# Modulation sums by row products on VectorE, one load queue, and k's low weight parts made in pieces

**Profiler page.** One profiled execution on the slowest core, in us unless ns is written; L12 is line 12 of the kernel. 1 busy time (PEld: TensorE's weight loads), 2 busy tenths in 40 slices (PEclk: granted clock), 3 DMA queues, 4 the chain that ended last, 5 costly groups with the idle time before them and its releaser, 6 DMA issues.

```text
span 514.8 us, 8285 instructions; the slowest of 8 cores (507.0 to 514.8 us)
## 1 busy us (share of the span) xinstructions
PE 471.8 (92%) x3423; PEld 276.5 (54%) x3423; DVE 272.0 (53%) x552; ACT 160.0 (31%) x370; POOL 56.5 (11%) x62
## 2 busy tenths in 40 slices
PE   0488989999999999999999999999999999999993
PEld 0336765656666874343444445556773356677530
DVE  0429689767798964645475450037694433333313
ACT  3542234222542330422222230051124342333411
POOL 2000132201020200000001000004360000000000
PEclk9999899898999999989898988889899989999998
DMA  7999999993955899999999999999999999999800
GB/s 204 295 332 326 316 308 319 327 340 159 302 216 218 251 332 338 342 341 341 348 325 328 344 337 349 344 336 320 329 346 342 343 346 344 337 341 337 307 2 20
DMA packets 23002, 154.85 MB, mean 301 GB/s; under 512 B 2708, under 2 KB 3788, under 8 KB 4532
## 3 DMA queue, kind: packets, MB, share of 16 engines
q1 hardware_dynamic: 15280, 109.40, 62.7%
q0 software_dynamic: 5760, 41.95, 24.4%
q10 hardware_dynamic: 1924, 2.97, 2.2%
HBM read 154.03 MB, written 0.27 MB: 300 GB/s over the span
## 4 chain that ended last, share of the span: by engine, by line
PE 78%; DVE 8%; DMA 6%; issue 3%; POOL 2%; ACT 2%; DVEq 0%; SPq 0%; POOLq 0%; ACTq 0%
PE psum L1008 19%; PE psum L1203 11%; PE psum L1194 6%; PE psum L1252 6%; PE psum L899 4%; PE psum L900 4%; PE psum L901 4%; PE psum L1258 4%; PE psum L1274 3%; PE psum L1143 3%; DMA raw<-w_chunks 2%; DMA ada_buf<-ada_w 2%; DVE acc L1384 2%; DMA x_ctx<-x_win 2%; PE psum L937 2%
## 5 line engine op out<-in xcount | busy, mean ns | idle before, releaser
L1008 PE MATMUL psum<-raw,h_f 128*98 128x512 f32 x208 | 102.6, 649 | 0.4 <-ACT h_f L620 0.4
L1384 DVE SCALAR_TENSOR_TENSOR acc<-ada_buf,cact,acc 128x512 f32<-128x512 f32 x126 | 98.6, 782 | 7.2 <-DMA ada_buf<-ada_w 3.0
L1638 DVE SCALAR_TENSOR_TENSOR taps<-psum,prm,taps 128x96 f32<-128x96 f32 (+1 forms) x176 | 38.7, 292 | 62.5 <-ACT taps L794 62.4
L1008 PEld LDWEIGHTS psum<-raw,h_f 128*98 128x98 f32 x208 | 35.9, 179 | 53.3 <-issue 52.9
L1203 PE MATMUL psum<-raw,h_f 128*64 128x256 f32 x480 | 57.4, 394 | 0.0
L470 POOL DMA_DIRECT2D ada_buf<-ada_w x40 | 21.5, 539 | 242.6 <-DVE acc L1384 200.8
L1203 PEld LDWEIGHTS psum<-raw,h_f 128*64 128x64 f32 x480 | 34.1, 141 | 19.1 <-issue 2.7
L794 ACT ACTIVATE taps<-psum,prm 128x96 f32<-128x96 f32 (+1 forms) x88 | 29.5, 416 | 35.8 <-PE psum L1176 18.0
L899 PE MATMUL psum<-hk_hi,w_hi 128*128 128x512 f32 x64 | 28.3, 442 | 4.7 <-DVE hk_lo L1427 2.8
L1194 PE MATMUL psum<-raw,h_f 128*32 128x128 f32 x960 | 30.8, 282 | 0.7 <-ACT h_f L620 0.7
L1597 DVE TENSOR_TENSOR xn<-psum,gate 64x512 f32<-64x512 f32 (+2 forms) x7 | 4.8, 689 | 47.5 <-PE psum L1236 27.8
(11 more groups left out here) (171 smaller groups left out, 624.2 us busy)
## 6 DMA issues: line engine op xcount, KB each, us to landing
raw<-w_chunks SPq DMA_DIRECT2D x102, 1024.0 KB, 28.3
ada_buf<-ada_w POOLq DMA_DIRECT2D x40, 1024.0 KB, 12.8
x_ctx<-x_win SPq DMA_DIRECT2D x2, 1024.0 KB, 10.2
bias<-rel_scratch ACTq DMA_DIRECT2D x2, 294.0 KB
xn<-rows ACTq DMA_DIRECT2D x1, 512.0 KB, 10.7
gate<-rows ACTq DMA_DIRECT2D x1, 512.0 KB, 10.4
x<-x_loc ACTq DMA_DIRECT2D x1, 392.0 KB
prm<-params ACTq DMA_DIRECT2D x1, 388.5 KB, 5.7
```

The costliest lines, as they stand in the source:

```text
L1008: last = M(psum[0:t, bank], h_f[:, k, 0:t], raw_half(h)[:, cols], start=(k == 0), stop=(k == DK - 1))
L1384: op = V.scalar_tensor_tensor(out=total, in0=place[:, k], scalar=factor, in1=total, op0=ALU.mult, op1=ALU.add)
L1638: op = V.scalar_tensor_tensor(out=tap, in0=psum[:, TR_AT[c % 2], t_in * j + back:t_in * j + back + t], scalar=col("ff", w), in1=tap, op0=A ...
```

**Timings so far.**

| quantity | before |
|---|---|
| time, median of 2 runs | 515.48 us (515.03 to 515.93) |
| the profiled execution | 516.71 us, span 514.8 us, cores 507.0 to 514.8 us |
| TensorE (PE) busy | 471.8 us, 92% |
| VectorE (DVE) busy | 272.0 us, 53% |
| ScalarE / GpSimd busy | 160.0 us / 56.5 us |
| moved by DMA | 154.85 MB, mean 301 GB/s |
| chain that ended last | PE 78%, DVE 8%, DMA 6% |
| first product of k, start | 37.77 us |
| start of the first product of up0 | 209.96 us |
| start / end of the products of dn1 | 487.36 / 506.42 us |

**Task.**

```python
c_act = jax.nn.silu(c)                                  # c: (1, 1024)
for layer in range(2):
    mod = c_act @ ada_w[layer] + ada_b[layer]           # ada_w[layer]: 1024 x 6144 float32
    sh1, sc1, g1, sh2, sc2, g2 = jnp.split(mod, 6, axis=-1)
    h = rmsnorm(x, norm_g[layer, 0]) * (1.0 + sc1) + sh1
    y = diff_attention(h, ...) if layer == 0 else conformer_conv(h, ...)
    x = x + g1 * y
    h = rmsnorm(x, norm_g[layer, 1]) * (1.0 + sc2) + sh2
    x = x + g2 * conv_ffn(h, ...)                       # 1024 -> 5632, taps, gate, 2816 -> 1024
return rmsnorm(x, final_g)
# diff_attention: qkv = h @ w_in; 8 heads with two maps each; relative bias; softmax; @ w_out
```

**Patch.**

`ada_w` comes from the host transposed, as 48 units of 1 MB, each two tiles of 128 output columns with their 1024 inputs along the free dimension. One `tensor_tensor_reduce` of VectorE for each tile multiplies it by silu(c), held broadcast over all partitions, and sums it into one column of `mod`; gates go back to rows by a diagonal matrix (GpSimd) and one product with ones. The window comes transposed too, its sums of squares are products with ones on TensorE, and one step for each of eight tiles of the inner dimension makes its activation ready; k is computed tile by tile over all eight PSUM banks. The low parts of k's weights are made by VectorE in pieces of 512 columns, two in each tile's step, and those of v by GpSimd. SyncE issues all weight and unit loads in one order; the ring has 9 slots. The bias of p2 and the final gain enter by one-row products.

```diff
--- before.py
+++ after.py
...
-SUMMED = 20
-RINGED = ADA - SUMMED
...
+UNITS = ([((0, SC1, m), (0, SH1, m)) for m in range(DK)]
+         + [u for layer, part in ((0, G1), (0, SC2), (0, SH2), (0, G2), (1, SC1), (1, SH1), (1, G1), (1, SC2), (1, SH2),
+                                  (1, G2)) for u in part_units(layer, part)])
+PARTS = [(layer, part) for layer in range(2) for part in range(6)]
+GATES = ((0, G1), (0, G2), (1, G1), (1, G2))
...
-FIRST = [("k", 0, 0), ("k", 1, 0), ("k", 0, 1), ("q", 0, 0), ("q", 0, 1), ("k", 1, 1), ("q", 1, 0), ("q", 1, 1),
+FIRST = [("k", 0, 0), ("k", 0, 1), ("k", 1, 0), ("k", 1, 1), ("q", 0, 0), ("q", 0, 1), ("q", 1, 0), ("q", 1, 1),
...
-SLOTS_ATT, SLOTS = 3, 8
-RING = (5, 3, 4, 6, 7, 2, 1, 0)
-ATT_HOME = (0, 2, 1, 4, 5, 3, 0, 2, 1, 4, 5, 3, 1, 4, 5, 3)
+SLOTS_ATT, SLOTS = 4, 9
+RING = (0, 6, 1, 4, 5, 7, 8, 2, 3)
+ATT_HOME = (0, 1, 2, 3, 4, 5, 6, 7, 0, 1, 2, 3, 4, 5, 6, 7)
...
+UNIT_PLACES, OWN_PLACES = 5, 3
+V_UNITS = 15
...
-            wait_landed(1)
+            def load_units(*units):
+                for u in units:
+                    place, landed, _ = unit(u)
+                    if earlier_unit(u) is not None:
+                        wait_summed(sp, earlier_unit(u))
+                    sp.dma_start(place[:].rearrange("p k n -> p (k n)"), ada_w[u]).then_inc(landed, 16)
+            load_units(0)
             load_half("k", 0, 0)
-            wait_landed(3)
+            load_units(1, 2)
+            load_half("k", 0, 1)
+            load_units(3, 4)
             load_half("k", 1, 0)
-            wait_landed(5)
-            load_half("k", 0, 1)
-            wait_landed(7)
+            load_units(5, 6)
+            load_half("k", 1, 1)
+            load_units(7)
             load_half("q", 0, 0)
+            load_units(8)
             load_half("q", 0, 1)
-            load_half("k", 1, 1)
-            load_after("q", 1, 0, ("k", 0, 0))
-            load_after("q", 1, 1, ("k", 1, 0))
-            load_after("v", 0, 0, ("k", 0, 1))
-            load_after("v", 0, 1, ("q", 0, 0))
-            load_after("v", 1, 0, ("q", 0, 1))
+            load_units(9)
+            load_after("v", 0, 0, ("k", 0, 0))
...
-            def load_ada(u):
-                place, landed, _ = unit(u)
-                if earlier_unit(u) is not None:
-                    wait_used(pool, earlier_unit(u))
-                elif place_of(u) >= 4:
-                    pool.wait_ge(half_used, HALF["q", 1, place_of(u) - 4] + 1)
-                pool.dma_start(place.rearrange("p k n -> p (k n)"), ada_w[u]).then_inc(landed, 16)
...
+            def lo(h):
+                pool.wait_ge(hi_done, pieces_before(h) + 1)
+                G.tensor_tensor(lo_half(h), raw_half(h), f(hi_of(h)[:]), ALU.subtract).then_inc(lo_done, 1)
...
+            far_bias(0)
+            far_bias(1)
+            pool.wait_ge(lo_done, 16)
+            lo(HALF["v", 0, 0])
+            lo(HALF["v", 0, 1])
+            gate_diag(0, 0)
+            lo(HALF["v", 1, 0])
+            lo(HALF["v", 1, 1])
+            gate_diag(0, 1)
...
-            for j in range(QT):
-                act.wait_ge(x_pair_in[j // 2], 16)
-                A.activation(xn[:], x_ctx[:, j], ACT.Square, accum_out=sm(CTX_SS + j)).then_inc(act_step, own.tick())
-                act.wait_ge(act_step, own.now())
-            inverse_rms(CTX_RI, CTX_SS, CTX_LN, EPS6, D, QT, P, ctx_rinv)
-            act.wait_ge(ctx_rinv, 1)
-            for j in range(QT):
-                A.activation(x_ctx[:, j], x_ctx[:, j], ACT.Copy, scale=sm(CTX_RI + j)).then_inc(ctx_xn, 1)
+            for pair in range(2):
+                act.wait_ge(x_pair_in[pair], 16)
+                for m in (0, 2) if pair == 0 else (4,):
+                    A.activation(x_sq[:, m:m + 2].rearrange("p m t -> p (m t)"), xt[:, m:m + 2].rearrange("p m t -> p (m t)"),
+                                 ACT.Square).then_inc(squared, 1)
...
+            act.wait_ge(stat_mm, 1)
+            A.activation(rstd[:], psum[:, MOD_AT], ACT.Ln, bias=sm(EPS6), scale=1.0 / D).then_inc(act_step, own.tick())
+            act.wait_ge(act_step, own.now())
+            A.activation(rstd[:], rstd[:], ACT.Exp, scale=-0.5).then_inc(rstd_ready, 1)
...
+            def tile_high(m):
+                act.wait_ge(tile_scaled, m + 1)
+                act.wait_ge(unit_summed, m + 1)
+                A.activation(hk_hi[:, m], xt[:, m], ACT.Identity, bias=mod_col(0, SH1, m)).then_inc(tile_hi, 1)
+            def tile_local(m):
+                A.activation(h_f[:, m], xt[:, m, S - 1:S - 1 - LOCAL:-1], ACT.Identity, bias=mod_col(0, SH1, m))\
+                 .then_inc(h_evac, 1)
...
+            def tile_squares(m):
+                if m < 6:
+                    pe.wait_ge(squared, m // 2 + 1)
+                else:
+                    pe.wait_ge(squared_dve, 1)
+                return M(psum[:, MOD_AT], ones[:], x_sq[:, m], start=(m == 0), stop=(m == DK - 1))
...
-            ada_product(1, 1)
-            mod_product(1)
-            keep_clock(2, PT_AT)
...
+            def k_tile(k):
+                h = HALF["k", k // 4, k // 2 % 2]
+                hi, lo = hi_of(h), lo_half(h)
+                pe.wait_ge(tile_ready, k + 1)
+                for i, m in enumerate(K_ORDER):
+                    if i % 4 == 0:
+                        pe.wait_ge(lo_done, pieces_before(h) + 2 * (k % 2) + i // 4 + 1)
+                    if k == 0 and m == PT_AT:
+                        pe.wait_ge(rel_read, 2)
+                    at_ = D * (k % 2) + P * m
+                    last = mm3(psum[:, m], (hi[:, at_:at_ + P], lo[:, at_:at_ + P]), (hk_hi[:, k], hk_lo[:, k]),
+                               k == 0, k == DK - 1)
+                    if k == DK - 1 and i < DK - 1:
                         last.then_inc(k_mm, 1)
-                    for step, n in beside[m]:
-                        step(n)
+                if k % 2:
+                    last.then_inc(half_used, 1)
...
-            late_sum(0)
             sum_taps(2)
             sum_taps(3)
-            late_sum(1)
-            late_sum(2)
+            keep_clock(4, RES_AT[0])
             tile_sum(0, sum_mm)
-            late_sum(3)
+            keep_clock(3, RES_AT[0])
...
-                    if k == 0 and not second:
-                        op = V.tensor_scalar(total, place[:, k], factor, None, ALU.mult)
-                    else:
-                        op = V.scalar_tensor_tensor(out=total, in0=place[:, k], scalar=factor, in1=total, op0=ALU.mult,
-                                                    op1=ALU.add)
...
+                for j, (layer, part, m) in enumerate(UNITS[u]):
+                    op = V.tensor_tensor_reduce(place[:, j], place[:, j], cact[:], 1.0, col("ada_b", mod_at(layer, part, m)),
+                                                ALU.mult, ALU.add, mod_col(layer, part, m))
+                op.then_inc(unit_summed, 1)
...
+            def lo_piece(h, piece):
+                dve.wait_ge(hi_done, pieces_before(h) + (piece + 1 if h == 0 else 4))
+                cols = piece_of(piece)
+                V.tensor_tensor(lo_half(h)[:, cols], raw_half(h)[:, cols], f(hi_of(h)[:, cols]), ALU.subtract)\
+                 .then_inc(lo_done, 1)
+            def tile(m):
+                summed(m)
+                wait_summed(dve, m)
+                V.scalar_tensor_tensor(out=gain[:, 0, m:m + 1], in0=mod_col(0, SC1, m), scalar=1.0, in1=col("norm_g", m),
+                                       op0=ALU.add, op1=ALU.mult).then_inc(tile_gain, 1)
+                if m == 0:
+                    dve.wait_ge(rstd_ready, 1)
+                dve.wait_ge(tile_gain, m + 1)
+                V.scalar_tensor_tensor(out=xt[:, m], in0=xt[:, m], scalar=gain[:, 0, m:m + 1], in1=rstd[:], op0=ALU.mult,
+                                       op1=ALU.mult).then_inc(tile_scaled, 1)
+                lo_piece(m // 2, 2 * (m % 2))
+                lo_piece(m // 2, 2 * (m % 2) + 1)
+                dve.wait_ge(tile_hi, m + 1)
+                V.scalar_tensor_tensor(out=hk_lo[:, m], in0=xt[:, m], scalar=mod_col(0, SH1, m), in1=f(hk_hi[:, m]),
+                                       op0=ALU.add, op1=ALU.subtract).then_inc(tile_ready, 1)
+            dve.wait_ge(x_pair_in[1], 16)
+            V.tensor_tensor(x_sq[:, 6:8], xt[:, 6:8], xt[:, 6:8], ALU.mult).then_inc(squared_dve, 1)
+            for m in range(DK):
+                tile(m)
...
+    k = list(w_in[:, D:2 * D].reshape(2, 4, P, D).transpose(0, 2, 1, 3).reshape(2, P, 4 * D))
...
-        pairs = window.reshape(QT // 2, 2, P, D).transpose(0, 2, 1, 3).reshape(QT // 2, P, 2 * D)
+        pairs = window.reshape(S, 2, 4, P).transpose(1, 3, 2, 0).reshape(2, P, 4 * S)
```

More of the change, by code:

```diff
@@ L58, with part_units, mod_at, summed_with @@
 SH1, SC1, G1, SH2, SC2, G2 = range(6)
[L59 to L62, removed]
-SUMMED = 20
-RINGED = ADA - SUMMED
+def part_units(layer, part):
+    return [((layer, part, 2 * i), (layer, part, 2 * i + 1)) for i in range(DK // 2)]
```

(209 more changed lines are left out.)

594 lines of the change are left out of this document (173 added, 421 removed).

**Effect.** The edit cost 3.6% of the run time.

The changed kernel takes 533.6 us (median of 11 runs, 529.29 to 559.71) against 515.07 us (10 runs): ratio 1.0362, 95% interval 1.0319 to 1.0405. It is slower by 3.6%, about 18.6 us. The profiled execution has a span of 529.5 us, on core 5. The ratio leaves out executions in which the cores of one die are slower at a lower granted clock, such as the one of 559.71 us.

The account below looks back on a forecast made before the run. The prediction took VectorE as the next limit and DMA, at 455 us, as nearly a second. Terms of -16, -6 and -4 us summed to -26 us, 489.5 us; it forecast 490 us, range 477 to 507 us.

Parts of the forecast that it names:

- the weights follow: Whole kernel: weight transfers keep up with the earlier work, 154.85 MB at 340 GB/s taking 455 us.
- the dip of the transfers beside v: Beside v: the queue's dip to 204 GB/s in the kernel before would be refilled.
- The first product of k at 22 us, -16 us: Start of k: 4 MB there at about 15 us, then about 6 us of squares, root and first tile's step; -16 us.
- The cost of a unit and of a tile: VectorE in k: 2.6 us for a unit, 5.7 us for a tile, against 5.5 us of products; about balanced.
- The feared half rate of the reduce form: VectorE: about 4.6 us for a unit, 7.7 us for a k tile, about 530 us; slower by over 2% had chance 0.06.
- Attention, -6 us: Attention: transposes, `ada_w` products and small sums leave TensorE, about 10 us, of which VectorE's queue leaves about 6.
- Convolution module, -4 us: Convolution module: late sums on TensorE go and clock-keeping products come, about -4 us.

**Why the prediction was wrong.**

It forecast 490 us and faster; the kernel takes 533.6 us and is slower, outside the range of 477 to 507 us.

**The main cause.** The 22.4 us lost in up1 and dn1 come from one wait in SyncE's single queue. The load of the last unit of `ada_w`, number 47, needs the place of unit 44, whose sum VectorE makes only beside chunk 2 of up1, at 434 to 436.8 us. The queue is held for 73.1 us by it, the DMA engines stand still for some 45 us of them, and the 25 weight loads of 1 MB behind it, none of which needs it, come late: TensorE waits 11.3 us in the middle of up1 and runs dn1 at the pace of the transfers. The experiments ran on a second chip and are given as ratios to the kernel before. With that one sum made ahead of up1 the ratio went from 1.0362 to 0.9955, 21 us, and the time from the first product of up1 to the end, in the median of the cores, from 119.2 to 96.9 us (98.5 before the change). In a kernel with GpSimd's work moved as well, the same sum was worth 23.9 us on one chip (529.01 to 505.11 us). With only the load moved three chunks later in the queue the ratio was 1.0085.

**The step that failed: "the weights follow".** The prediction took the number of bytes and the full rate, 154.85 MB at 340 GB/s, for the course of the transfers. The rate was near that in most slices in which the queue was fed. But the change puts loads of two kinds, with waits on two engines, in one order, and the forecast didn't ask of each wait when it would be released. The program of the change has all that is needed: the places of the units (three from unit 15 on), the position of unit 47, and `summed(44)` in the list for chunk 2. In the kernel before, GpSimd issued the 40 loads of `ada_w` outside the ring, and waited at most 15.0 us for a sum; no weight load stood behind such a wait. The forecast also had the dip of the transfers beside v refilled; it moved instead, to 218 GB/s from 120 to 140 us. The Trainium skill, page "DMA: Bandwidth & Descriptors", section "Issuing engines are not separate DMA queues", says that issuing from several engines saves only sequencer time, usually little. For the rate the trace agrees (351 GB/s in the best slice before the hold-up with one queue, 348 with two before the change); but what SyncE alone did in its order included a wait of 73.1 us here.

**The first product of k at 22 us, -16 us: mis-sized.** It came at 31.7 us, -6.1. The forecast had the data there at about 15 us. Window and silu(c) were, and the first square was ready at 14.7 us (unit 0 landed at 18.5 us, still ahead of the root), but squares, root and the first tile took 17 us and not 6. VectorE and ScalarE in this stretch of the kernel after:

```profile
24.62 0.69 ACT L575 ACTIVATE rstd<-psum,small 128x512 f32<-128x512 f32 x1 [3.15 <-PE psum L897]
```

```profile
26.00 1.68 DVE L1282 SCALAR_TENSOR_TENSOR xt<-xt,gain,rstd 128x512 f32<-128x512 f32 x1 [4.79 <-ACT rstd L577]
27.60 3.40 DVE L1270 TENSOR_TENSOR w_lo<-raw,w_hi 128x512 fp32r<-128x512 f32 x2
30.93 0.74 DVE L1287 SCALAR_TENSOR_TENSOR hk_lo<-xt,mod,hk_hi 128x512 fp32r<-128x512 f32 x1
```

The sums of squares, eight float32 products with the two small ones for the bias between them, ran from 14.7 to 24.6 us; the first four (eight matmul instructions) alone took 5.35 us, on a TensorE that had idled 8.3 us, with a mean granted clock of 0.83 in the first 20 us; the other four took 3.70 us. The lines of 1.68 and 3.40 us are stretched by GpSimd's additions for the far keys, which run from 24.8 to 29.9 us: in the second tile the same steps take 0.75 and 1.29 us. That is 3 us; on the second chip the first product came at 33.3 us with these additions beside it and at 30.5 us with them moved away.

**The cost of a unit and of a tile: right where GpSimd was idle.** Forecast were 2.6 us for a unit and 5.7 us for a tile; measured 2.4 us (two reduces of 1.21 us from start to start) and 5.26 us (34.30 to 39.56 us from tile to tile). The feared half rate of the reduce form, the way given to the slower side, didn't come. The slower side came by a way that the prediction didn't name; that it had put about 530 us on that side is chance.

**Attention, -6 us: measured -1.6** (from -6.1 at k to -7.7 at up0). The small products did go from TensorE. In their place came reduces of VectorE stretched by GpSimd's steps (1.28 us each alone, up to 5.6 us), behind the last of which TensorE idled 4.4 us for VectorE, and a chain at the end: TensorE idles 4.6 us for the normalised heads, which VectorE makes only after unit 26, for whose landing it waits 3.7 us.

**Convolution module, -4 us: measured -2.4** (from -5.3 at p1 to -7.7 at up1). Between up0 and p1, for which the prediction had no term, 2.4 us were given back (from -7.7 to -5.3); in dn0 TensorE now has two groups of gate products of 1.3 and 1.0 us.

So the forecast of speed would have been too high without the hold-up too: with it taken away the kernel is 0.45% faster than before, and not 5%. In the traces of the first chip the steps up to up1 sum to -7.7 us. Why less than this arrives on the second chip (0.45% are 2.3 us) stays open. Two things fit: TensorE waits 7.6 us for weights in dn0 there, and had no such wait in the trace before; and the mean granted clock of the runs is 0.957 with the sum moved, against 0.985 for the kernel before. As that kernel was not traced on the second chip, what either costs is not shown.

**What to carry to other kernels.**

When loads of several kinds are put in one queue, write beside each load the event that frees its place and the time of that event. One load whose place comes free late holds back all behind it, whatever they need, and a ring of slots can't help if it isn't filled. In a page of the profile, a run of zeros in the transfer rate with TensorE still busy is the warning; here the loss showed up only some 40 us later as waits for weights. And where transfers are near their limit, part of a gain made early can be given back at the next stage that eats weights fastest: with GpSimd's steps moved away dn0 started 3.0 us earlier and the stage behind it 2.0 us.

**What the runs showed of the hardware.**

VectorE and GpSimd stood in each other's way more than forecast. A reduce of 128x1024 with two inputs in SBUF takes 1.28 us; started 1.1 to 1.8 us into a GpSimd subtraction of 128x2048 it took 5.6 us (two cases; 3.75 us in a third) and ended 1.1 us after that step. As 1.1 of its 1.28 us were left then, it seems to have stood still until the step ended rather than run slower. It went the other way too: GpSimd's step took 4.5 us when VectorE was idle at its start, 5.6 us when it began beside a VectorE reduce that ran for 1.1 us more, and 6.3 us when it began beside two VectorE steps that ran for 1.8 us more. VectorE does the same subtraction in 2.3 us. The Trainium skill, page "SBUF — State Buffer", section "Who interferes with whom", states that a VectorE instruction with two SBUF inputs contends with a GpSimd instruction that reads SBUF; the trace agrees, with 5.6 us beside 1.28. Yet with v's low parts made by VectorE and the far keys moved, the ratio to the kernel before changed by nothing that can be measured (1.0379 against 1.0362 with the hold-up, 0.9942 against 0.9955 without); that edit also makes TensorE wait 10.8 us for those low parts, so the price of the interference alone is not isolated.
